# Direct products of a chunked state-space scan, one per lag instead of one per output step and lag

## The diff under test

`outputs(ch)` forms the direct products by lag: one product per lag, over the columns of all positions that this lag serves (160, 120, 80 and 40 columns), in place of ten of 40 columns. They stand ahead of the wait for the state, and the first of them opens the bank over all 160 columns; the 32 products from the state follow in one piece and add to it. The products and sums are the same, in another order. The program has the wait for the direct weights and for the bank ahead of both, as before.

```diff
-                pe.wait_ge(s_state, 2 * ch + 2)
                 if ch == 0:
                     pe.wait_ge(s_direct_d, KC)
                 if ch >= 2:
                     pe.wait_ge(s_gelu, ch - 1)
                 out = bank[6 + ch % 2]
+                for lag in range(STEP):
+                    mm(out[:, lag * OUT_N:STEP * OUT_N].rearrange("p (s k) -> p s k", k=OUT_N), direct[:, ch, lag],
+                       uT[:, ch, 0:STEP - lag, FIRST_OUT:STEPS_N], start=lag == 0, stop=False)
+                pe.wait_ge(s_state, 2 * ch + 2)
                 for s in range(STEP):
                     cols = slice(s * OUT_N, s * OUT_N + OUT_N)
                     for c in range(2):
                         for q in range(4):
-                            mm(out[32 * q:32 * q + 32, cols], c_wide[:, s + 1, c, 4 * ch + q], seen_state[ch % 2][:, c, q],
-                               start=c == 0, stop=False)
-                    for i in range(s + 1):
-                        last = mm(out[:, cols], direct[:, ch, s - i], uT[:, ch, i, FIRST_OUT:STEPS_N], start=False, stop=i == s)
+                            last = mm(out[32 * q:32 * q + 32, cols], c_wide[:, s + 1, c, 4 * ch + q],
+                                      seen_state[ch % 2][:, c, q], start=False, stop=s == STEP - 1 and c == 1)
                 last.then_inc(s_y, 1)
```

## What the kernel has to compute

```python
def s5_scan_one(u, lb_re, lb_im, bb_re, bb_im, c_re, c_im, d):
    ...
    _, _, xr, xi = lax.associative_scan(combine, (a_re, a_im, bu_re, bu_im), axis=0)
    y = jnp.einsum('gcp,sgp->sgc', c_re, xr) - jnp.einsum('gcp,sgp->sgc', c_im, xi)
    return y + d * u
```

## Where the time went without the edit

| | |
|---|---|
| median of 3 runs | 1049.71 us (1036.39 to 1057.8) |
| span of the profiled execution (slowest core, core 6) | 1059.4 us |
| spans of the 8 cores in it | 951.3 to 1059.4 us |
| PE busy | 628.1 us (59%) |
| DVE busy | 610.3 us (58%) |
| POOL busy | 509.1 us (48%) |
| direct products L1662, PE busy | 32.8 us, 160 records, mean 353 ns |

### Profiler output for the unedited kernel

How to read it: one execution, slowest core, us unless ns; L and a number is a source line. 1 busy time by engine, 2 the same in 40 slices (tenths; PEclk the granted TensorE clock), 3 DMA queues, 4 the chain that set the end, 5 groups by cost and what they waited for, 6 DMA issues and landing times.

```text
span 1059.4 us, 9109 instructions; the slowest of 8 cores (951.3 to 1059.4 us)
## 1 busy us (share of the span) xinstructions
PE 628.1 (59%) x3040; PEld 316.1 (30%) x3040; DVE 610.3 (58%) x1353; ACT 136.1 (13%) x256; POOL 509.1 (48%) x451
## 2 busy tenths in 40 slices
PE   4898999979201990098109830287147876700487
PEld 1587778977200320021003110122011123300112
DVE  7894443566567517770786354951991037697901
ACT  6463000121200100010001100000000012210000
POOL 3024002110767667864876643675786200068870
PEclk9687665798555785599659965599567865655698
DMA  8838657897999999999999999999989967999894
GB/s 281 289 100 239 200 183 210 263 326 255 308 321 323 327 330 326 327 321 324 317 320 318 321 338 334 327 324 333 325 284 321 325 221 229 294 297 322 285 299 162
DMA packets 87823, 305.88 MB, mean 289 GB/s; under 512 B 13152, under 2 KB 13792, under 8 KB 87392
## 3 DMA queue, kind: packets, MB, share of 16 engines
q0 software_dynamic: 60128, 216.56, 63.4%
q1 hardware_dynamic: 26928, 88.02, 25.1%
q10 hardware_dynamic: 720, 0.71, 0.2%
HBM read 305.12 MB, written 0.13 MB: 288 GB/s over the span
## 4 chain that ended last, share of the span: by engine, by line
DMA 36%; PE 34%; issue 13%; DVE 10%; POOL 5%; ACT 2%; SPq 0%; POOLq 0%; DVEq 0%
DMA big<-u_tab,big 21%; DMA big<-v_tab,big 13%; PE upper L1753 10%; PE lower L1535 5%; POOL big L685 5%; PE lower L1620 3%; PE upper L1662 3%; PE inner L1630 2%; PE lower L1588 2%; DVE pT_before L1299 2%; DMA big<-w_cond 1%; DVE big L1299 1%; PE upper L1659 1%; PE inner L1576 1%; PE inner L1557 1%
## 5 line engine op out<-in xcount | busy, mean ns | idle before, releaser
L1753 PE MATMUL upper<-big 128*32 128x512 f32 x768 | 302.4, 687 | 327.3 <-DVE big L1309 293.6
L685 POOL DMA_INDIRECT big<-u_tab,big x192 | 232.1, 1209 | 249.4 <-DVE big L1279 133.8
L685 POOL DMA_INDIRECT big<-v_tab,big x192 | 231.5, 1206 | 88.4 <-issue 43.7
L1753 PEld LDWEIGHTS upper<-big 128*32 128x32 f32 x768 | 71.0, 119 | 547.5 <-DVE big L1309 295.7
L1299 DVE SCALAR_TENSOR_TENSOR big<-big 128x1024 bf16<-128x1024 f32 x96 | 117.4, 1223 | 154.0 <-DMA big<-u_tab,big 153.1
L1299 DVE SCALAR_TENSOR_TENSOR pT_before<-big 128x1024 bf16<-128x1024 f32 x96 | 117.6, 1225 | 40.8 <-DMA big<-u_tab,big 40.1
L518 POOL DMA_DIRECT2D big<-w_cond x28 | 15.1, 541 | 120.1 <-PE inner L1630 65.3
L1535 PE MATMUL lower<-big,ring 128*128 128x160 f32 x384 | 66.8, 340 | 6.7 <-ACT big L730 4.8
L1535 PEld LDWEIGHTS lower<-big,ring 128*128 128x128 f32 x384 | 63.2, 221 | 11.1 <-DMA ring<-peer_wq 5.0
L1317 DVE COPY big<-upper 128x512 f32<-128x512 f32 x2 | 1.4, 692 | 105.0 <-PE upper L1753 105.0
L888 ACT COPY big<-upper 128x512 f32<-128x512 f32 x10 | 5.5, 588 | 253.6 <-PE upper L1753 253.6
(11 more groups left out here) (305 smaller groups left out, 799.3 us busy)
## 6 DMA issues: line engine op xcount, KB each, us to landing
cring<-w_cond SPq DMA_DIRECT2D x34, 512.0 KB, 9.1
big<-w_cond POOLq DMA_DIRECT2D x28, 512.0 KB, 9.9
cond_late<-w_cond SPq DMA_DIRECT2D x28, 512.0 KB, 9.3
big<-w_cond SPq DMA_DIRECT2D x22, 512.0 KB, 8.1
ring<-w_in SPq DMA_DIRECT2D x8, 512.0 KB, 5.5
ring<-w_glu SPq DMA_DIRECT2D x8, 512.0 KB, 5.3
ring<-w_out SPq DMA_DIRECT2D x8, 512.0 KB, 8.1
ring<-peer_wq SPq DMA_DIRECT2D x8, 512.0 KB, 9.9
```

Of the source, the lines that this page charges most:

```text
L685: nc.gpsimd.indirect_dma_start(gathered[:, n % GATHERS], None, (U_TAB if table == "u" else V_TAB)[g // SEEN], bass.IndirectOffsetOnAxis(id ...
L1753: done = mm(bank[SUM_BANKS[half]][part, :], spread[:, g % 2, s], gathered[:, k, half * 512:half * 512 + 512], start=s < QUAD, stop=s >= EX ...
```

## Expected

PE's instruction stream was taken to bound the scan stage. Core 6: 1059.4 - 21 + 3 = 1041; a core like 4 or 5 gains 16 - 5 = 11. Weighted, the median gains 16 us: 1034 us, range 1020 to 1048.

## On the chip

New time over old: 0.9845, so faster.

| | before | after |
|---|---|---|
| median of 4 runs each | 1047.47 us (1036.39 to 1057.8) | 1030.16 us (1024.85 to 1036.29) |
| ratio | | 0.9845, 95% interval 0.9804 to 0.9885 |
| span of the profiled execution | 1059.4 us, core 6 | 1027.6 us, core 4 |
| PE busy, records | 628.1 us, 3040 | 564.7 us, 2944 |
| DVE busy, POOL busy | 610.3, 509.1 us | 610.6, 507.8 us |

The changed kernel is 1.55% faster; 1.5% was forecast (1034 us).

The account below looks back on a forecast made before the run.

Parts of the forecast that it names:

- PE bounds the scan stage: From first to last output product, PE is busy throughout (84.5 us on core 6), so each microsecond removed shortens the stage.
- What a chunk saves: Output products of one chunk: 6.47 to 3.41 us at clock 0.50, 4.27 to 2.27 at 0.81; 1.58 us at full clock.
- the rival with a gain of 4 us: Wide direct products cost as the single ones did, only turns are won: 1045 us; chance 0.19 shared with the transfers rival.
- The price of a record: A direct record in the output products costs 0.216 us at clock 0.50 and 0.135 at 0.81, against the Skill's 107 ns.
- The clock held at its mean: Scan stage stays at mean clock 0.60 on core 6 and 0.78 on core 5, so 21 and 16 us are saved.
- the clock rises: Rival: the shorter scan stage stays at clock 0.81, transfers need 54 us, core 6 gains 27: 1023 us; chance 0.18.
- up to 1 us once: Reloaded L1588 rows in the scan stage: one place has 7.9 us against 8.1 to land, so PE waits up to 1 us.
- Given back behind the scan: In the stage up to the first gather, transfer waits return 3 us on core 6 and 5 on core 5.
- The gathers pass an early start on whole: A late start of the expert gathers reaches the end whole, so an early one, 15 to 20 us, was taken to too.
- The median: Gains of 18 us on core 6 and 11 on cores like 4 or 5, weighted nearer the slow one: 16 us, 1034.
- Transfers take most of it back: Rival: PE waits for bursts of L1588 rows and early columns, 13 us given back: 1045 us; chance 0.19 shared with dear products.
- The clock falls elsewhere: Rival: denser products bring clock 0.81 to the expert sums L1753, costing up to 24 us: 1056 us; chance 0.05.

Follow-up runs that it names:

- The half rows: Changed kernel with half of each of the 24 L1588 rows left out of transfers, both product halves taken from the half present: 1019.69 us, 0.9783.
- the last run of the changed kernel: The changed kernel without edit, run beside versions with another order of the early columns on one chip: 1022.9 us, 0.9819.
- ten products ahead: Against the kernel before, ten direct products of 40 columns all ahead of the wait, 32 state products in one piece: 1035.1 us, 0.9921.
- the light version of the kernel before: Kernel before with half of each of the 30 early conditioning columns left out of the transfers: 1035.04 us, 0.9932.
- The light columns: Half of each early conditioning column left out of the transfers, in both kernels: changed kernel 1018.91 us (0.9748), kernel before 1035.04 us (0.9932).

## Review

### Why the prediction came out, step by step

**PE bounds the scan stage: right for the kernel before.** It does not any longer: rows and PE now end nearly together. The half rows put PE's own work at 46 to 47 us, whole rows at 50 to 52.

**What a chunk saves: right at the two clocks that it was worked out for, a little low.** 3.06 at 0.50 and 2.00 at 0.81 were forecast; measured are 6.47 - 3.19 = 3.28 and 4.27 - 2.05 = 2.22 (2.05 on core 6 of the last run of the changed kernel). The chunk of after came out as worked out, 0.22 below in both. The step "the saving is a fixed amount of clocked work, 1.58 us at full clock" missed the kind of the turns: at 1.00 the saving is 1.92, since the turns are time that does not shrink with the clock. The Trainium skill, "TensorEngine Tiling (Array Packing)", section "Key Properties", says that a change of the tiling mode drains the engine. The trace agrees that such a change costs: 0.63 us at 1.00 for those that a chunk loses. That wide products could be dear, the rival with a gain of 4 us, is refuted by 1.79.

**The price of a record.** By the Trainium skill, "TensorE: Matmul & The Clock Gate", section "LDWEIGHTS (loading the stationary operand)", a load of 128 columns takes 107 ns, which the prediction read as holding at any clock. With ten products ahead, twenty records at 1.00 took 115.29 - 112.94 = 2.35 us with the turn in front, 0.112 each from start to start. So the trace agrees at 1.00 to 5%, and differs at 0.81 (0.135) and 0.50 (0.216): the price of a record goes with the clock, and going by the rows was right.

**The clock held at its mean: wrong.** The sum multiplied a fixed amount of clocked work by the clock of before, and gave "the clock rises" 0.18, on the ground that "PE was busy all through this stage and its mean was still 0.60". Work came out as said: core 5 had 68.30 x 0.78 = 53.3 us at full clock, and now has 51.90 x 0.86 less the 4.3 idle, nearly all of which fell at a clock of 1.00: 40.3; 13.0 less, against 8 x 1.58 = 12.6. But 40.3 at 0.78 would be 51.7 us of busy time, and it took 47.56: the clock gave 4 us on top. Core 6 is 32 us shorter in this stage (84.50 to 52.0), not 21, and 33 in the execution where it had 0.81 at its highest, as before (51.50). How much of the rise the change brings, and how much one execution differs from the next, is not shown: in the light version of the kernel before, whose scan stage PE also fills, the four cores had 0.74 to 0.82 and took 65.0 to 71.2 us, and none had the 0.60 of core 6.

**Rows that wait "up to 1 us once": wrong.** PE stood idle for 4.3 us in the stage of core 5, 2.6 of them until a row landed, and the half rows shorten the stage by about 5 us. The working took 8.1 us from issue to landing as a constant; on core 6 it is 9.5 over the same stretch, and up to 13 for rows issued at 114 to 125 us on core 4. The two errors, clock and rows, cancel on core 5: 68.3 - 16 = 52.3 forecast, 51.90 measured. That is luck.

**Given back behind the scan: right in kind, and the size lies in the spread.** 3 us on core 6 and 5 on core 5 were taken. On core 6 it is 3.4 in the first execution (83.7 after, 80.3 before); on cores 4 and 5 it is 7.4 and 7.5, 4.6 and 5.7, 3.6 and 3.0 in the three. A stage behind it "that is over 5 us longer" was named as a sign of being wrong, and it came in two of them. The light columns show that transfers are the cause of some 5 us. Its term counted waits alone; on core 5 of the first execution 3.1 of the 7.6 us are the lower clock. "At worst" 13 us was not reached.

**The place ahead of the wait is worth nothing: right.**

**The gathers pass an early start on whole: neither shown nor refuted.** From the first gather to the end, cores 4 to 7 took 784 to 795 us before and 791 to 798, 783 to 793 and 770 to 786 in three executions of the changed kernel. That spread is larger than the 9 us in question; what sets it stays open.

**The median.** Forecast were 18 us on a core like 6 and 11 on one like 5, weighted to 16. From the first output product to the first gather, cores 4 and 5 won 9, 12 and 14 to 17 us in the three executions, against 145.2 and 144.6 before, and core 6 won 29 to 32 against its 164.8. The median fell by 17, 17 and 21 us in three measurements. So the 11 us are borne out, the 18 are well below what core 6 shows, and the weights are not borne out: of the 45 other runs of the kernel before that stand beside the experiments, 5 had a core of 4 to 7 with a mean clock below 0.73, where core 6 had 0.709. So a median is seldom set by such a core. That the weighted 16 us came within 1 to 5 us of the three measurements is luck in part, and which terms make up the rest of the median's gain stays open.

**The rivals.** Two of them happened at once. "Transfers take most of it back" (1045) has its mechanism and nearly its price, about 5 us in the scan stage and 3 to 8 behind it on cores 4 and 5, against the 13 of the rival. "The clock rises" (1023) has its too: the scan stage of core 6 came to 51.5 at the 0.81 that it named (52.0 at a higher clock) where it said 54, and the first gather 29 to 32 us early where it said 27. They offset each other, and the time in the middle is that of the forecast, which had neither at its size. "The clock falls elsewhere" (1056) did not happen: the mean clocks of cores 4 to 7 are 0.76 to 0.78, not below those of before.

### What to carry to other kernels

When work is taken from the engine that bounds a stage, add up the transfers that were hidden under it with the landing times of a full queue, not those of the slack one, first in that stage and then in the next: here PE's busy time in core 5's scan stage fell by 21 us (68.3 - 47.6), 4.3 came back as idle time in that stage and 3 to 8 as a longer stage behind it. Price products of few columns by records, which go with the clock, and changes of the weight shape as time, which does not; and read both at two clocks before one number is made of them. A mean clock is a result of the old stage and no constant of the core; give its change a case of its own with as much weight as the main one.

### What was not expected of the hardware

The granted clock rose while PE stayed busy. With the turns alone removed, PE was busy for 57.59 of 57.60 us, as fully as before, and the mean clock of the stage was 0.86 on core 5, not 0.78; with the records alone removed it was 0.84 to 0.89 on six cores. On core 4 without turns it was 0.77 all the same. What in the work of before brought the falls to 0.50 in the middle of the stage is not settled by these runs: neither edit shows one there on cores 4 to 7 in its one execution, and neither leaves PE idle for more than 1.4 us of the stage.

The other is that turns are a price in time. Nothing in the rows at one clock shows that; it takes the same chunk at two.
